# Summing a conditioning vector over the partitions: GpSimd in place, or products with a matrix of ones

**Trace summary.** One profiled execution on the slowest core, in us unless ns is written; L12 is line 12 of the kernel. 1 busy time (PEld: TensorE's weight loads), 2 busy tenths in 40 slices (PEclk: granted clock), 3 DMA queues, 4 the chain that ended last, 5 costly groups with the idle time before them and its releaser, 6 DMA issues.

```text
span 1779.0 us, 20464 instructions
## 1 busy us (share of the span) xinstructions
PE 1574.3 (88%) x4830; PEld 818.1 (46%) x4830; DVE 1381.5 (78%) x3012; ACT 706.8 (40%) x2000; POOL 811.3 (46%) x554
## 2 busy tenths in 40 slices
PE   8999999999999988888888888888888888888887
PEld 7888878777534433333333333333333333333332
DVE  5788977678698787778777777887777788777777
ACT  5233423546244343333433343343343334334334
POOL 2000000000145346665566667556766666576763
PEclk9999999999999999999999999999999999999999
DMA  6565562331399999999999999999999999999996
GB/s 240 194 223 184 207 259 90 123 143 60 144 422 421 421 421 421 421 420 416 422 422 421 421 421 422 422 421 423 422 422 422 422 422 422 422 423 421 422 423 287
DMA packets 92996, 620.72 MB, mean 349 GB/s; under 512 B 11393, under 2 KB 11409, under 8 KB 23569
## 3 DMA queue, kind: packets, MB, share of 16 engines
q0 software_dynamic: 77936, 566.81, 77.1%
q1 hardware_dynamic: 14864, 53.00, 8.1%
q10 hardware_dynamic: 144, 0.26, 0.0%
HBM read 617.94 MB, written 2.10 MB: 349 GB/s over the span
## 4 chain that ended last, share of the span: by engine, by line
PE 36%; DMA 28%; POOL 12%; issue 9%; DVE 8%; DVEq 3%; ACT 2%; POOLq 0%; ACTq 0%; SPq 0%
DMA arena<-in_experts,idx 27%; POOL arena L452 12%; PE ps L701 10%; PE ps L463 7%; PE ps L464 7%; PE ps L465 7%; DVE arena L1553 4%; PE ps L640 2%; PE ps L606 2%; DVEq L1371 1%; DMA arena<-in_w_in 1%; ACT arena L963 1%; ACT stats L961 1%; DVEq L1387 0%; PE ps L573 0%
## 5 line engine op out<-in xcount | busy, mean ns | idle before, releaser
L701 PE MATMUL ps<-arena 128*128 128x512 f32 x2048 | 1000.6, 617 | 189.4 <-ACT arena L963 177.0
L452 POOL DMA_INDIRECT arena<-in_experts,idx x512 | 788.0, 1539 | 644.4 <-PE ps L701 268.6
L701 PEld LDWEIGHTS ps<-arena 128*128 128x128 f32 x2048 | 356.4, 190 | 784.1 <-ACT arena L963 500.8
L1553 DVE CUSTOM_DVE_ANT_0 arena<-arena,ada 128x1024 f32<-128x1024 f32 x448 | 548.7, 1225 | 177.7 <-DMA arena<-in_experts,idx 165.4
L959 ACT ACTIVATE lnw<-lnw 128x1 f32<-128x1 f32 x512 | 104.1, 203 | 692.9 <-DVE lnw L1553 692.4
L963 ACT ACTIVATE arena<-ident,stats 128x128 f32<-128x128 f32 x512 | 206.0, 402 | 36.4 <-issue 0.5
L961 ACT ACTIVATE stats<-lnw 128x1 f32<-128x1 f32 x512 | 151.3, 296 | 35.9 <-issue 0.7
L415 POOL DMA_DIRECT2D arena<-in_w_ada x24 | 12.8, 532 | 221.7 <-DVE ada L1086 217.1
L1553 DVE CUSTOM_DVE_ANT_0 arena<-arena 128x1024 f32<-128x1024 f32 x64 | 78.1, 1220 | 12.4 <-DMA arena<-in_experts,idx 12.2
L1086 DVE SCALAR_TENSOR_TENSOR ada<-arena,cact,ada 128x512 f32<-128x512 f32 x96 | 72.2, 752 | 19.4 <-DMA arena<-in_w_ada 11.7
L463 PE MATMUL ps<-xT_hl,w_hl 128*128 128x512 f32 x192 | 75.3, 392 | 2.9 <-DVE xT_hl L1052 1.6
(11 more groups left out here) (273 smaller groups left out, 1733.3 us busy)
## 6 DMA issues: line engine op xcount, KB each, us to landing
arena<-in_w_ada POOLq DMA_DIRECT2D x24, 1024.0 KB, 5.5
arena<-in_w_in SPq DMA_DIRECT2D x43, 512.0 KB, 3.4
arena<-in_experts,idx POOLq DMA_INDIRECT x512
arena<-in_w_out SPq DMA_DIRECT2D x14, 512.0 KB, 5.7
lnw<-in_w_in SPq DMA_DIRECT2D x8, 512.0 KB, 4.2
arena<-in_w_grp POOLq DMA_DIRECT2D x4, 1024.0 KB, 7.5
arena<-in_w_out SPq DMA_DIRECT2D x1, 4096.0 KB, 13.0
arena<-in_w_q SPq DMA_DIRECT2D x1, 4096.0 KB, 12.1
```

The costliest lines, as they stand in the source:

```text
L452: nc.gpsimd.indirect_dma_start(slot(n), None, experts, bass.IndirectOffsetOnAxis(ap=idx[:, e, n:n + 1], axis=0)).then_inc(arr[n % RING], 16)
L701: last = mm(ps[half][:, :], lhsT=diag[:, n % RING, :], rhs=slot(n)[:, DM + half * T:DM + (half + 1) * T], start=(e == 0 and n == 0), stop= ...
L1553: nc.vector.tensor_tensor_reduce(out=urow, in0=urow, in1=rows, scale=1.0, scalar=0.0, op0=ALU.mult, op1=ALU.add, accum_out=dots[:, e, n:n ...
```

**Timings so far.**

- time, median of 3 runs: 1780.76 us
- profiled execution, span: 1779.0 us
- PE busy: 1574.3 us (88%)
- DVE busy: 1381.5 us (78%)
- ACT busy: 706.8 us (40%)
- POOL busy: 811.3 us (46%)
- PE, products with ones (L491): 24 passes of 592 ns (median)
- DVE, multiply-adds of `ada` (L1086): 96, 72.2 us in all, 752 ns each
- POOL, idle before the loads of `w_ada` (L415): 221.7 us, 217.1 of it until DVE L1086

**Reference program.**

```python
c_act = silu(c)                                  # 1024
ada = c_act @ w_ada + b_ada                      # 6 x 1024: w_ada is 1024 x 6144
sh1, sc1, g1, sh2, sc2, g2 = split(ada, 6)
h = rmsnorm(x, norm1_g) * (1 + sc1) + sh1        # first mixer of layer 2
...
x = x + g1 * y
h = rmsnorm(x, norm2_g) * (1 + sc2) + sh2        # before the experts
x = x + g2 * peer(h, ...)
```

**Modification.** The sums over the partitions are made by GpSimd, in place in SBUF, with `partition_all_reduce`. GpSimd's queue also issues the loads of `w_ada`: the fold of part p stands behind load 2p + 3, and the last one behind all loads. The products with ones, their PSUM banks, ScalarE's copies and the semaphores between them are gone; VectorE's four scalings read SBUF in place of PSUM. ScalarE's code is placed at another offset (`ACT_SLOT`).

```diff
--- before.py
+++ after.py
@@ -25,16 +25,13 @@
 PAIR0 = (0, 2, 5, 8, 10)
 NPAIR = 12
 ADA_RING = 2
-GAP_BANKS = (0, 1, 4, 5, 0, 1, 4, 5)
-GAP_SUMS = (4, 5, 6, 7, 10, 11, 8, 9)
-EARLY = 4
 W_OUT2_ORDER = (0, 1, 2, 4, 5, 6, 7, 3)
 LATE2 = 10
 LATE_SLOTS = tuple(range(8, 40, 2)) + tuple(range(39, 49))
 Y2_BANK = (0, 2, 4, 2)
 FETCH = 128
 WARM = 11
-DVE_SLOT, ACT_SLOT = 88, 105
+DVE_SLOT, ACT_SLOT = 88, 113
 WSLOTS = 4
 NIN = NG * 8
 NWO = 16
@@ -201,10 +198,6 @@
 
             return n + 1 if n < NSEQ else n + 1 - NRES
 
-        def ada_bank(p):
-
-            return ps[4 + p] if p < EARLY else ps[GAP_BANKS[GAP_SUMS.index(p)]]
-
         def ada_part(p):
 
             return ada[:, p // 2, p % 2 * ADA_W:(p % 2 + 1) * ADA_W]
@@ -253,9 +246,8 @@
         yin_ready = sem("yin_ready")
 
         ada_acc = sem("ada_acc")
-        acc_mm = sem("acc_mm")
+        ada_sum = sem("ada_sum")
         ada_zero, norm2_in = sem("ada_zero"), sem("norm2_in")
-        ada_copied, ada_scaled = sem("ada_copied"), sem("ada_scaled")
         yout_mm = sem("yout_mm")
         h1_ready, h1_tr = sem("h1_ready"), sem("h1_tr")
 
@@ -421,6 +413,11 @@
                     pool.wait_ge(grp_mm, GC * g)
                 pool.dma_start(wgrp.rearrange("p c d -> p (c d)"), w_grp[g, :, :]).then_inc(grp_arr, 16)
 
+            def sum_ada(p):
+
+                pool.wait_ge(ada_acc, 2 * p + 2)
+                nc.gpsimd.partition_all_reduce(ada_part(p), ada_part(p), P, bass.bass_isa.ReduceOp.add).then_inc(ada_sum, 1)
+
             nc.gpsimd.memset(ada[:, :, :], 0.0).then_inc(ada_zero, 1)
             pool.wait_ge(ada_zero, 1)
             pool.dma_start(ada[0:1, :, :].rearrange("p q f -> p (q f)"),
@@ -435,6 +432,9 @@
                 for g in range(1, NG):
                     if b == 2 * PAIR0[g] + 1:
                         load_grp(g)
+                if b % 2 and b > 2:
+                    sum_ada((b - 3) // 2)
+            sum_ada(NPAIR - 1)
 
             pool.wait_ge(yout_mm, NT)
             nc.gpsimd.memset(bdr, 0.0).then_inc(bd_zero, 1)
@@ -484,11 +484,6 @@
             pe.wait_ge(consts, 5)
             for n in range(WARM):
                 mm(ps[7][:, 0:P], lhsT=ones[:, :], rhs=ident[:, :], start=True, stop=True)
-
-            def sum_ada(p):
-
-                pe.wait_ge(ada_acc, 2 * p + 2)
-                mm(ada_bank(p)[:, :], lhsT=ones[:, :], rhs=ada_part(p), start=True, stop=True).then_inc(acc_mm, 1)
 
             for g in range(NG):
                 for s in range(2 * GC):
@@ -523,13 +518,8 @@
             for c in range(NWO - NRES):
                 pe.wait_ge(lo_ready, NIN + c + 1)
                 pe.wait_ge(yin_lo_ready, min(2 * (c % 8) + 2, NKP))
-                if c == 5:
+                if c == 8:
                     pe.wait_ge(z_ready, NKP)
-                    for p in range(EARLY):
-                        sum_ada(p)
-                if c == 8:
-                    pe.wait_ge(ada_copied, 2)
-                    pe.wait_ge(ada_scaled, 2)
                 for t in range(NT):
                     if c == 0:
                         pe.wait_ge(yin_ready, NKP - NT + t + 1)
@@ -553,12 +543,6 @@
                         transpose_h1(t - 2)
                 last.then_inc(yout_mm, 1)
             transpose_h1(NT - 2)
-            for i, p in enumerate(GAP_SUMS):
-                if i < 4:
-                    pe.wait_ge(h1_lo, 2 * (GAP_BANKS[i] % 4) + GAP_BANKS[i] // 4 + 1)
-                else:
-                    pe.wait_ge(ada_copied, 2 + i - 4 + 1)
-                sum_ada(p)
             transpose_h1(NT - 1)
 
 
@@ -580,10 +564,6 @@
                     pe.wait_ge(lo_ready, n + 1)
                     if j:
                         pe.wait_ge(read_by[s], j)
-                    if j == 0 and s < 2:
-                        pe.wait_ge(ada_copied, 2 + 4 + s + 1)
-                    if j == 0 and s == GB:
-                        pe.wait_ge(ada_scaled, 3)
                     chunk_mm(ps[s], hl_of(n), h1T_hl, halves=h1_lo if n == FIRST2 else None)
                     if j and s == XR:
                         head_means(2 * j - 2)
@@ -593,8 +573,6 @@
                         pe.wait_ge(cx_ready, j + 1)
                         if j:
                             pe.wait_ge(rn_ready, 2 * j)
-                        else:
-                            pe.wait_ge(ada_scaled, 4)
                         mm(ps[5][:, :], lhsT=bdr[:, j, :], rhs=cx[:, 0:T], start=True, stop=True).then_inc(gates_mm, 1)
                         mm(ps[6][:, :], lhsT=bdi[:, j, :], rhs=cx[:, 0:T], start=True, stop=True).then_inc(gates_mm, 1)
 
@@ -798,16 +776,8 @@
             hi_part(NIN + 2)
             for c in range(NKP - GC, NKP):
                 yin_hi_part(c)
-            def copy_ada(p, nth):
-
-                act.wait_ge(acc_mm, nth)
-                nc.scalar.copy(ada_part(p), ada_bank(p)[:, :]).then_inc(ada_copied, 1)
-
             for n in range(NIN + 3, FIRST2 + WSLOTS - 1):
                 hi_part(n)
-                if n == NIN + 7:
-                    for p in range(2):
-                        copy_ada(p, p + 1)
 
 
             def root_of_squares(row, junk, nth):
@@ -830,17 +800,11 @@
                 act.wait_ge(var_ready, t + 1)
                 nc.scalar.activation(stats[:, 13:14], stats[:, 13:14], ACT.Sqrt,
                                      bias=stats[:, 16:17]).then_inc(root_ready, 1)
-                if t == NT - 1:
-                    for i in range(3):
-                        copy_ada(GAP_SUMS[i], EARLY + i + 1)
                 root_of_squares(xres[:, t, :], junk1, t + 1)
                 if t in (1, 2):
                     h1_hi_part(t - 1)
-            copy_ada(GAP_SUMS[3], EARLY + 4)
             h1_hi_part(NT - 2)
-            copy_ada(GAP_SUMS[4], EARLY + 5)
             h1_hi_part(NT - 1)
-            copy_ada(GAP_SUMS[5], EARLY + 6)
 
             act.wait_ge(lrate_ready, 2)
             act.wait_ge(pads2, 1)
@@ -1086,11 +1050,11 @@
                     last = stt(dst, w, ck, dst, ALU.mult, ALU.add)
                 last.then_inc(ada_acc, 1)
 
-            def ada_scale(p, nth, norm):
-
-                dve.wait_ge(acc_mm, nth)
+            def ada_scale(p, sums, norm):
+
+                dve.wait_ge(ada_sum, sums)
                 c = slice(p % 2 * ADA_W, (p % 2 + 1) * ADA_W)
-                stt(ada_part(p), ada_bank(p)[:, :], 1.0, norm[:, c], ALU.add, ALU.mult).then_inc(ada_scaled, 1)
+                stt(ada_part(p), ada_part(p), 1.0, norm[:, c], ALU.add, ALU.mult)
 
             def window(g, s):
                 w = WINDOWS[g]
@@ -1180,7 +1144,7 @@
                 if c < 4:
                     ada_half(2 * PAIR0[NG] + c)
             dve.wait_ge(ntmp_in, 16)
-            for p in range(2, EARLY):
+            for p in range(2, 4):
                 ada_scale(p, p + 1, ntmp)
 
             def first_half(t):
@@ -1241,8 +1205,8 @@
             h1_lo_part(NT - 2)
             h1_lo_part(NT - 1)
             dve.wait_ge(norm2_in, 16)
-            for i in (6, 7):
-                ada_scale(GAP_SUMS[i], EARLY + i + 1, norm2g)
+            for p in (8, 9):
+                ada_scale(p, NPAIR, norm2g)
 
 
             nc.vector.memset(xrp[:, 0:3], 0.0)
```

**Forecast.** TensorE was taken to set the pace up to 331 us, with the expert stage moving with that part's end; -3.4 - 0.2 + 1.7 + about 0.3 = -1.6 us gave 1779.2 us, range 1776.6 to 1796.

**Outcome.** The edit cost 0.62% of the run time.

The changed kernel takes 1791.43 us (median of 4 runs, 1791.11 to 1792.86) against 1780.58 us before (4 runs): 10.85 us more, a ratio of 1.0062 with a 95% interval of 1.0048 to 1.0077. The forecast was 1779.2 us. The profiled executions have spans of 1789.3 and 1779.0 us, 10.3 us apart.

A forecast was written before the change was run, and what follows sets the result against it.

The forecast's parts named there:

- only about 0.3 us: Last term of the forecast sum, added as a loss of about 0.3 us after the terms for TensorE's products and clock.
- its example of the other side: Strongest slower case: a fold takes 15 us, loads slip in two groups by about 7.5 us each, time about 1793 us.
- the four early sums: First four sums with ones, eight TensorE passes in the chain for 3.43 us; removing them saves about 3.4 us.
- a fold is safe if it fits into GpSimd's queue: Between two loads in GpSimd's queue, a fold up to about 7 us is free; 5 to 9 us likeliest.
- nothing changes before the first fold: Start of the kernel: the prediction names no change there and gives it no term.
- The price of the idle gap: TensorE idles 6.8 us in the normalisation gap; if its clock halves behind it, 1.7 us is lost on average, even odds.
- the eight late products: The other eight sums with ones, 7.13 us of TensorE, in the normalisation gap where TensorE waits for VectorE anyway.
- the gap itself gains next to nothing: Normalisation gap: removing the other eight sums and ScalarE's copies gains 0 to 0.3 us, entered as 0.2.

**Why the prediction was wrong.**

The forecast was a small gain (1779.2 us, most likely within 0.2%); the kernel became 10.85 us slower. The main cause is GpSimd's side of the exchange, in two parts that the forecast didn't have at all: the hold that a fold puts on VectorE (6.1 us) and the code library that a fold needs (5.1 us). Beside the products on TensorE and the clock its sum held only about 0.3 us, and nothing for the start. Its range, up to 1796 us, takes in the measured time, and its example of the other side, 1793 us, lies near it; that is luck, for the example had folds of 15 us and late loads, and neither came.

- **That the four early sums on TensorE are worth 3.4 us was right.** With folds over 8 columns in place of 512, the stretch from the end of the groups to the end of the output product took 88.88 us against 92.33 before: 3.45 us less.
- **That a fold is safe if it fits into GpSimd's queue failed.** The forecast asked only whether the fold delays the loads behind it, free up to about 7 us, with 5 to 9 us as its likely length. A fold took 3.37 us, better than assumed, and the loads weren't late: VectorE's wait for them fell from 11.7 to 4.5 us. What was missing is that a VectorE instruction beside a fold is held up: the same four multiply-adds took 5.03 us beside one and 3.23 without. Over 12 folds VectorE was busy 22.1 us more. In the four groups TensorE nowhere waited for it; at the start of the output product and within it TensorE stood idle for 2.08 and 1.89 us, and behind the first of these the granted clock was 0.66 for 5 us. With folds over 8 columns TensorE had no idle time there, VectorE's busy time went back to 1381.7 us and the kernel to 1785.66 us; the stretch from the end of the groups to the end of the output product took 88.88 us in place of 94.96, 6.1 us less.
- **That nothing changes before the first fold failed; no term of the sum stood for the start.** GpSimd stood still for 8.32 us in front of the iota at the start (the GpSimd instruction that writes indices; the identity matrix and TensorE's first products come behind it), and the first weight product came at 14.94 in place of 5.88 us; 5.12 us of this reached the end of the groups. With one more load of the first library behind the last fold, where GpSimd has nothing to do for 56.9 us, the idle time fell to 0.31 us and the kernel took 1787.06 us, 4.4 us less. So the stall belongs to the switch of libraries: an execution finds the library that the one before it left. The load of the second library costs much the same (8.76 us in front of the first fold) and nothing of the path that shows, since VectorE takes up the load behind it (issued at 74.1 us) only at 92 us, and TensorE doesn't wait. The Trainium skill, page GPSIMD Engine Reference, section Instruction dispatch, says that the first call to a freshly loaded kernel pays a load of about 6 us with no instruction to be seen in the profile. The traces agree with the kind, and measure 7.5 to 9.2 us before the first fold and 7.6 to 8.3 us before the iota.
- **The price of the idle gap was right in kind.** Without the eight late products TensorE idles while VectorE normalises the last tile. If its clock fell behind that, up to half of 7.13 us was to come back, 1.7 us on average at even odds; it fell, and cost 2.0 us. After 6.41 us of idle time the granted clock was 0.50 (the level of 1.2 GHz), and the stretch from the first product behind the gap to the first gate product of layer 2 took 13.01 us in place of 10.97. With eight products put back into the gap the clock stayed at 1.00, it took 11.00 us, and the kernel took 1789.6 us. The Trainium skill, page TensorE: Matmul & The Clock Gate, Part 1, says that the gate's idle state is 1.2 GHz; the trace agrees. The products in the gap were thus no burden to TensorE but kept its clock.
- **That the gap itself gains next to nothing was right**: 10.29 us after, 10.21 before. The first product behind it waits for an operand of VectorE in both (0.64 and 1.11 us).

The balance: 5.1 (library) + 6.1 (VectorE held up) + 2.0 (clock) - 3.45 (sums) + 0.1 (gap) + 0.45 (between the gate product and the experts, not followed up) = 10.3 us, the difference of the profiled spans. With all three prices taken away (the library loaded back, folds over 8 columns, the gap filled) the kernel takes 1777.73 us, under the 1780.21 before, and its first fetch of experts comes 3.41 us earlier than before: the gain that the forecast had seen. It leaves out sums, so it shows the causes and is no replacement.

**What to carry to other kernels.**

Work that moves to an idle engine has to be priced on the engines that share something with it, not only in its own queue: ask which instruction will run beside it, and look in the trace for the same instruction with a longer duration. An instruction of a new kind can bring a load of code with it, which is also paid at the next start; a fall in speed at a place that the diff doesn't touch is a hint of it, and here a load put back into idle time hid it. A product that seems to do nothing useful in a gap may be what keeps TensorE's clock: fill the gap or count the slower stretch behind it.

**What the runs showed of the hardware.**

- The state of GpSimd outlives an execution: the kernel before has the same load of the first library in its program and no stall (iota at 1.14 us), since nothing had replaced it; the changed one stands still for 8.32 us, and with the first library loaded back at 267.6 us for 0.31.
- A fold over 128 partitions takes 3.37 us for 512 columns and 0.72 us for 8 (means of 12).
- Each of the 12 folds (3.2 to 4.1 us) holds up one VectorE instruction, by 0.8 to 3.0 us over its time without a fold; the twelve add up to 22.6 us, which is the rise in VectorE's busy time (22.1). Single instructions grew from 0.75 to 2.56 us, from 0.68 to 2.73 us and from 1.22 to 3.59 us. Those of 512 columns end about 0.45 us ahead of the fold's recorded end, those of 1024 columns less than 0.1 us behind it. All that were held read two tensors from SBUF. The Trainium skill, page GPSIMD Engine Reference, section Key points, names contention between GpSimd and VectorE instructions with two SBUF inputs; the trace agrees. Whether instructions that read PSUM are spared, and why the hold is shorter than the fold, these runs don't tell.
- Behind 2.08 us of idle time in the output product TensorE's granted clock fell (0.66 on average from 236 to 241 us), behind 1.89 us it didn't (1.00 from 272 to 276 us).
